# Recurrent gates on two pairs of PSUM banks, and the squared decay from ScalarE's Exp

### Which function is being tuned?

```python
def rg_lru(x, h_prev, w_a, b_a, w_i, b_i, lam):
    r = jax.nn.sigmoid(block_diag(x, w_a, b_a).astype(jnp.float32))
    i = jax.nn.sigmoid(block_diag(x, w_i, b_i).astype(jnp.float32))
    log_a = -LRU_C * r * jax.nn.softplus(-lam.astype(jnp.float32))
    a = jnp.exp(log_a)
    mult = jnp.sqrt(-jnp.expm1(2.0 * log_a))
    bterm = mult * i * x.astype(jnp.float32)
    ...
    h = A * h_prev.astype(jnp.float32)[:, None] + Bc

def layer(...):
    xn = rmsnorm(x, g_mix)
    u_lru, y_lru, q, k, v, gates = jnp.split(xn @ w_in, IN_SPLITS, axis=-1)
    xc, lru_conv_new = causal_dwconv(u_lru, lru_conv_prev, w_lconv, b_lconv)
    h, lru_h_new = rg_lru(xc, lru_h_prev, w_a, b_a, w_i, b_i, lam)
    br_lru = (h * jax.nn.gelu(y_lru)) @ w_br_lru
    ...
    x = x + (g[:, :, 0] * br_lru + g[:, :, 1] * br_attn) @ w_out
    gate_pre, up = jnp.split(rmsnorm(x, g_ffn) @ w_up, [D_FF], axis=-1)
    gc, ffn_conv_new = causal_dwconv(gate_pre, ffn_conv_prev, w_fconv, b_fconv)
    x = x + (jax.nn.gelu(gc) * up) @ w_down
```

### What was edited?

The gate products of chunk (j, n) go to PSUM banks 7 and 1, or 5 and 6, in turn, where they all went to 5 and 6. PE therefore waits for the gates' reading of the chunk before the last, not of the last. Banks 7 and 1 have other users, so the first gate product also waits for the earlier batches of bank 1, and a later batch of that bank for the gates. The squared decay is `exp(2 * log_a)`, made by ACT from the same input as the decay with a third column of constants, in place of GpSimd's product (and of DVE's, for the last block). GpSimd's two masking products stay and wait for the decay alone.

```diff
-        lamc = main.put("lamc", [P, 2, KT])
+        lamc = main.put("lamc", [P, 3, KT])
...
+        def gate_banks(j, n):
+            return (5, 6) if (3 * j + n) % 2 else (7, 1)
...
                 a = FA[j % 3]
-                if j < KT - 1:
-                    pool.wait_ge(r_a, j + 1)
-                    if j > 1:
-                        pool.wait_ge(r_b, j - 1)
-                    G.tensor_tensor(SQ[j % 2][:, :], a[:, :], a[:, :], ALU.mult).then_inc(r_sq, 1)
-
-                pool.wait_ge(r_sq, j + 1)
+                pool.wait_ge(r_a, j + 1)
                 G.tensor_tensor(a[:, 0:SEQ:OWN], a[:, 0:SEQ:OWN], V("starts", 0, NCORES), ALU.mult)
...
+                elif (kind, t) == ("bra", 3):
+                    pe.wait_ge(ri_out, 3 * KT - 1)
...
                 if 3 * j + n == 0:
                     pe.wait_ge(s_wab, 16)
                     pe.wait_ge(a_out, GROUPS)
-                else:
-                    pe.wait_ge(ri_out, 3 * j + n)
+                    pe.wait_ge(batch_out, FIRST["bra"])
+                elif 3 * j + n > 1:
+                    pe.wait_ge(ri_out, 3 * j + n - 1)
...
-                        last = mm(bank[5 + m][to, 0:cn], wab[of, j, m, :], XC[j % 2][of, c0:c0 + cn], start=True, stop=True)
+                        last = mm(bank[gate_banks(j, n)[m]][to, 0:cn], wab[of, j, m, :], XC[j % 2][of, c0:c0 + cn], start=True, stop=True)
...
+                r_bank, i_bank = (bank[b] for b in gate_banks(j, n))
...
                 A(TH[:, :], FA[j % 3][:, :], ACT.Tanh, bias=lamc[:, 0, j:j + 1], scale=lamc[:, 0, j:j + 1])
+                if j > 1:
+                    act.wait_ge(r_b, j - 1)
+                A(SQ[j % 2][:, :], FA[j % 3][:, :], ACT.Exp, bias=lamc[:, 2, j:j + 1], scale=lamc[:, 2, j:j + 1]).then_inc(r_sq, 1)
                 A(FA[j % 3][:, :], FA[j % 3][:, :], ACT.Exp, bias=lamc[:, 1, j:j + 1], scale=lamc[:, 1, j:j + 1]).then_inc(r_a, 1)
...
-                D.tensor_scalar(lamc[:, 1, :], ac, -4.0, None, ALU.mult).then_inc(s_lamc, 1)
+                D.tensor_scalar(lamc[:, 1, :], ac, -4.0, None, ALU.mult)
+                D.tensor_scalar(lamc[:, 2, :], ac, -8.0, None, ALU.mult).then_inc(s_lamc, 1)
...
             def one_minus(j):
-                if j == KT - 1:
-
-                    dve.wait_ge(r_a, j + 1)
-                    D.tensor_tensor(SQ[j % 2][:, :], FA[j % 3][:, :], FA[j % 3][:, :], ALU.mult).then_inc(r_sq, 1)
                 dve.wait_ge(r_sq, j + 1)
```

More of the change, by code:

```diff
@@ L759, in gates_out @@
                     act.wait_ge(s_out, 16 * 3)
-                A(FA[j % 3][:, ck], bank[5][:, 0:cn], ACT.Tanh, bias=halfb[:, 2 * KT + j:2 * KT + j + 1], scale=0.5)
+                r_bank, i_bank = (bank[b] for b in gate_banks(j, n))
+                A(FA[j % 3][:, ck], r_bank[:, 0:cn], ACT.Tanh, bias=halfb[:, 2 * KT + j:2 * KT + j + 1], scale=0.5)
                 for e in range(2):
                     here, there = slice(HD * e, HD * e + HD), slice(HD - HD * e, P - HD * e)
-                    last = A(FI[j % 3][here, ck], bank[6][there, 0:cn], ACT.Tanh, bias=halfb[there, 3 * KT + j:3 * KT + j + 1], scale=0.5)
+                    last = A(FI[j % 3][here, ck], i_bank[there, 0:cn], ACT.Tanh, bias=halfb[there, 3 * KT + j:3 * KT + j + 1], scale=0.5)
                 last.then_inc(ri_out, 1)
```

### What does the profiler show before the change?

One profiled execution on the slowest core, in us unless ns is written; L12 is line 12 of the kernel. 1 busy time (PEld: TensorE's weight loads), 2 busy tenths in 40 slices (PEclk: granted clock), 3 DMA queues, 4 the chain that ended last, 5 costly groups with the idle time before them and its releaser, 6 DMA issues.

```text
span 490.8 us, 8454 instructions; the slowest of 8 cores (479.5 to 490.8 us)
## 1 busy us (share of the span) xinstructions
PE 454.1 (93%) x3168; PEld 426.0 (87%) x3168; DVE 262.6 (54%) x447; ACT 178.7 (36%) x290; POOL 76.6 (16%) x48
## 2 busy tenths in 40 slices
PE   2989999979999985988879897999999999999998
PEld 2979998969988874867758697999999999999997
DVE  2378678887635688988989876123323323330000
ACT  2233442636636785585674761011211011110000
POOL 0002320235301251332423201020000000000000
PEclk9988889878999999789888989888888888888889
DMA  7999994623600111010110697885786878787100
GB/s 216 312 339 319 318 317 139 220 85 130 172 7 38 45 44 43 1 43 6 40 44 0 200 314 271 288 259 197 274 243 232 253 227 245 235 242 232 48 17 13
DMA packets 25815, 81.80 MB, mean 167 GB/s; under 512 B 2956, under 2 KB 7216, under 8 KB 25776
## 3 DMA queue, kind: packets, MB, share of 16 engines
q1 hardware_dynamic: 25440, 80.73, 51.7%
q10 hardware_dynamic: 336, 0.53, 0.3%
HBM read 80.09 MB, written 1.16 MB: 166 GB/s over the span
## 4 chain that ended last, share of the span: by engine, by line
PE 72%; DVE 10%; ACT 7%; issue 5%; DMA 4%; SPq 1%; DVEq 0%; ACTq 0%
PE banks L458 47%; PE banks L510 16%; DMA w<-W 4%; PE banks L474 3%; PE banks L633 2%; DVE FI L1054 2%; ACT SQ L778 2%; DVE XC L1026 1%; ACT L760 1%; DVE SQ L1043 1%; DVE XC L1024 1%; ACT FI L763 1%; ACT w_hi L672 1%; DVE x_raw L940 1%; PE banks L549 1%
## 5 line engine op out<-in xcount | busy, mean ns | idle before, releaser
L458 PE MATMUL banks<-hg,w 128*128 128x134 f32 (+1 forms) x720 | 99.8, 312 | 0.0
L458 PEld LDWEIGHTS banks<-hg,w 128*128 128x128 f32 x720 | 99.7, 222 | 0.0
L458 PEld LDWEIGHTS banks<-xg,w 128*128 128x128 f32 x512 | 73.1, 223 | 14.0 <-issue 13.3
L458 PE MATMUL banks<-xg,w 128*128 128x136 f32 x512 | 75.1, 315 | 10.8 <-DMA w<-W 10.8
L510 PE MATMUL banks<-x_hi,w_hi 128*128 128x352 f32 (+1 forms) x208 | 73.8, 355 | 0.0
L510 PE MATMUL banks<-x_lo,w_hi 128*128 128x352 f32 (+1 forms) x208 | 70.8, 340 | 0.0
L510 PE MATMUL banks<-x_hi,w_lo 128*128 128x352 f32 (+1 forms) x208 | 70.6, 339 | 0.0
L510 PEld LDWEIGHTS banks<-x_hi,w_hi 128*128 128x128 f32 x208 | 42.2, 203 | 13.1 <-issue 13.0
L458 PE MATMUL banks<-act_f,w 128*128 128x134 f32 x384 | 50.8, 303 | 0.0
L458 PEld LDWEIGHTS banks<-act_f,w 128*128 128x128 f32 x384 | 50.8, 215 | 0.0
L394 POOL TENSOR_TENSOR w_lo<-w,w_hi 128x1024 fp32r<-128x1024 f32 x12 | 30.3, 2528 | 127.0 <-ACT w_hi L672 127.0
(11 more groups left out here) (169 smaller groups left out, 595.0 us busy)
## 6 DMA issues: line engine op xcount, KB each, us to landing
w<-W SPq DMA_DIRECT2D x140, 512.0 KB, 5.4
x_raw<-x SPq DMA_DIRECT2D x2, 1408.0 KB, 16.5
x_raw<-x SPq DMA_DIRECT2D x1, 1424.0 KB, 17.7
xq<-xq SPq DMA_DIRECT2D x1, 544.0 KB, 5.7
wab<-wab SPq DMA_DIRECT2D x1, 512.0 KB, 12.9
o_y<-y_sb SPq DMA_DIRECT2D x2, 201.0 KB
o_k<-kn ACTq DMA_DIRECT2D x1, 356.0 KB
vec<-vecs SPq DMA_DIRECT2D x1, 336.0 KB, 12.5
```

What stands on the lines that cost most here:

```text
L458: last = mm(out, w[:, k * P:(k + 1) * P], rhs, start=kk == 0, stop=kk == parts * KT - 1)
```

### What were the times without the change?

| | before |
|---|---|
| median of 3 runs | 493.57 us |
| the profiled execution | 492.35 us |
| its span, slowest core (core 4) | 490.8 us |
| spans of the eight cores | 479.5 to 490.8 us |
| mean granted TensorE clock, core 4 | 0.866 |
| PE busy | 454.1 us (93%) |
| DVE busy | 262.6 us (54%) |
| ACT busy | 178.7 us (36%) |
| POOL (GpSimd) busy | 76.6 us (16%) |
| chain that ended last | PE 72%, DVE 10%, ACT 7%, issue 5%, DMA 4% |

### What was expected?

The prediction took the DVE and ACT loop to bound the recurrent stage. Its terms, 9 + 1.3 - 1.5, gave about 9 us saved, so 485 us, range 481 to 491 (faster 0.87, same 0.06, slower 0.07).

### What happened to the run time?

Run time went down by 2.4%.

The changed kernel took 482.04 us (median of 6 runs, 480.13 to 482.88) against 492.94 us before (6 runs, 491.40 to 493.89): 0.976 of the time, 95% interval 0.973 to 0.979. That is 2.4% faster, some 11 us.

A forecast was written before the change was run, and what follows sets the result against it.

The forecast's parts named there:

- the loop of DVE and ACT sets the pace: Recurrent stage, about 143 to 302 us: DVE is at work through nearly the whole turn of about 19.5 us.
- the second pair of banks lets PE past its wait for ACT only to wait elsewhere: Gate products in the recurrence: PE then waits for GpSimd's split of the weights; little gain expected from this by itself.
- GpSimd's square holds up DVE: Recurrence: VectorE stands still beside GpSimd's product, or the reverse; some 1.5 us lost in about six turns, 9 us.
- the last turn saves the 1.26 us of DVE's own square: Last turn: VectorE makes the square on the path to the end; 1.26 us goes, entered as 1.3 in the sum.
- ACT's eight Exps of 1.26 us are hidden: Recurrence: ACT idles over 3 us each turn before its root, so the added Exps should be hidden in the loop.
- The masks left on GpSimd: Recurrence: two small masks now meet DVE's scan, costing 0.2 to 0.3 us a turn, 1.5 us in all.
- a denser PE would be granted a lower clock: FFN after the recurrence: the end moves with the stage, less a little if PE's clock is lowered.

### Why the prediction came out right

The kernel became 10.9 us faster because GpSimd no longer makes the square, a product of 1060 columns, at the moment when DVE (VectorE) runs the instructions that set the pace of the recurrence. A turn below is the time from one of DVE's products with ACT's root to the next; there are eight blocks and so seven turns.

It was argued that in the recurrence the loop of DVE and ACT sets the pace, not PE. It does: with ACT's square DVE was held up for some 1.5 us less per turn and the turns became that much shorter, 19.5 to 18.0 us. PE's clock had no say in it: with a granted clock of 0.81 from 180 to 220 us the turns were 18.0 us, and with 0.95 as well.

It was argued that the second pair of banks lets PE past its wait for ACT only to wait elsewhere. In the changed kernel this wait (15.8 us) is gone, and PE waits 7.5 us for GpSimd's split of the weights and 5.4 us for the convolution. With the second pair of banks alone, the square left on GpSimd, the turns stayed at 19.5 us and the kernel took 492.19 us against 494.64, 0.5% less, and where that lies was not found. With ACT's square alone, on one pair of banks, the seven turns were as short as with both (109.69 us against 109.53).

It was argued that GpSimd's square holds up DVE for about 1.5 us a turn, 9 us in all. This is the main cause of the measured outcome. The scan took 3.93 us where GpSimd's product of 1060 columns began just before it, and 2.37 where it did not; where the scan came first, GpSimd's product took 4.06 us instead of 1.97 and DVE's next instruction, of 130 columns, 1.72 instead of 0.29. In the first turn it was a predicated copy of 36 columns that took 1.94 us instead of 0.20. Putting a product of 1024 columns back on GpSimd that serves nothing, with everything else of the change kept, took the 130-column product to 2.15 us, the first four turns to some 19.86 and the kernel to 494.38 us, against 494.64 for the kernel before on that chip. So it is the time on GpSimd that cost, not the wait for the square. The first six turns gave 1.75, 1.58, 1.56, 1.45, 1.55 and 1.01 us, 8.9 us together. The sixth gave 1.01 of the 1.43 us that its product of 130 columns became shorter by; DVE stood 0.46 us ahead of its next convolution there, and the trace does not show for what. This case shows a block by turns, one engine standing until the other's instruction is over, and not two engines that both run slower: GpSimd's product that began at 257.20 was over at 259.17, and the scan that began at 257.47 was over 2.23 us after that, about its own length. The Trainium skill, "SBUF — State Buffer", section "Who interferes with whom", says the same of a VectorE instruction with two SBUF inputs beside a GpSimd instruction that reads SBUF: the second to issue blocks until the first is through. The traces of scan and product agree with that rule.

It was argued that the last turn saves the 1.26 us of DVE's own square. The last turn became 1.37 us shorter (10.77 to 9.40). There the Exp for the square stands on the path, but in the place of the decay's own Exp, which now runs beside DVE.

It was argued that ACT's eight Exps of 1.26 us are hidden in its wait before the root. ACT still waits 20.5 us there in eight blocks (25.8 in eight before), and in the first five turns what DVE's instructions became shorter by, 1.4 to 1.7 us, came off the turn in full.

Two terms were mis-sized, both to the careful side. The masks left on GpSimd were put at 0.2 to 0.3 us a turn, 1.5 in all. They cost the turns nothing: in the first five they start inside the scan, wait it out (1.53 us instead of 0.21), and DVE's next products still take 0.29 and 0.16 us. And the stretch ahead of the first turn was left out: GpSimd's square of the first block held up a copy of 36 columns on DVE, 1.70 us against 0.20, on all eight cores. On the slowest cores of the two profiles the first product with the root comes 1.30 us earlier (177.49 to 176.19), and by the median of the eight cores 0.7 us; other things, the clock among them, move it as well. With these two the sum for the slowest cores is 8.9 + 1.4 + 1.3, 11.6 us, against 9 as forecast and 10.9 measured by the medians.

It was feared that a denser PE would be granted a lower clock afterwards. In the profiles of before and after the MLP ran at 0.81 both times, 291 and 292 products in 40 us on the slowest cores. Behind the recurrence as a whole the clock moved both ways, from 0.86 to 0.84 on core 0 and from 0.82 to 0.85 on core 2, so the loss that was feared is not shown. It is not excluded either: on another chip the changed kernel had more executions with cores at the low clock than the kernel before, and its median was 476.80 us against 465.14, though at equal clock its cores were 12.2 us shorter (449.1 against 461.3 at 0.95 and more).

### What carries over to other kernels?

Where an engine sets the pace and one of its instructions is now long and now short for the same shape, look at what GpSimd runs at that moment: the lengths of both, side by side, show who stands for whom. A cheap instruction on an idle GpSimd can cost the length of its overlap with VectorE, and moving it to ScalarE pays even if ScalarE then does more work. A tiny instruction on GpSimd that started inside a long one of VectorE cost nothing here, since it was GpSimd that waited. The changed kernel may have such a loss left, which no run here tested: five times a convolution step of VectorE takes 2.2 to 2.3 us beside GpSimd's split of the weights, and 0.46 without it.

A wait in the profile that vanishes is no gain as long as the loop that sets the pace lies elsewhere; take the period of the loop before and after. And where the time of the slowest core can be of two kinds, compare cores of the same clock before believing a median.

### What did the runs show of the hardware that was not expected?

The clock of the MLP has two kinds of stretch whatever the kernel: the granted clock is 0.81 of 2.4 GHz as the mean of a stretch, or 1.00, the upper level, with PE busy for the full 40 us in both. The lower one gives 291 products in 40 us against 350. It costs 25 to 27 us behind the recurrence (165.2 to 166.9 us against 192.1 from the last product with the root to the end, cores of one profile of the changed kernel), and up to some 30 us of a core's span where the stages ahead run at a lower clock too: in one run of the kernel before, one pair of cores had spans of 459.9 and 461.4 us and another 491.7 and 492.6.

The two cores of a pair (0 and 1, 2 and 3, and so on) mostly shared the kind, but the cores of one die did not. In a profile of the kernel with ACT's square on one pair of banks cores 0 and 1 stood at 449.8 and 452.3 us, and cores 2 and 3 of the same die at 479.2 and 478.9. Stretches of cores 1 and 2 in that profile:

```profile
340.00:380.00 40.00, 40.00 (x350) 40.00 (x349) 14.26 (x46) 5.75 (x13) 0.00 (x0) 1.00 0.92 295
...
340.00:380.00 40.00, 40.00 (x291) 40.00 (x290) 12.33 (x40) 6.58 (x14) 0.00 (x0) 0.81 0.82 251
```

The Trainium skill, "TensorE: Matmul & The Clock Gate", section "Seeing it yourself", names a limiter that takes a whole die to 13/16 of the clock, 81.2%. The level of 0.81 agrees; that a whole die goes there does not hold here, where two pairs of one die differ in the same stretch.

Which pair gets which differed from run to run of one kernel and from chip to chip. The time of the slowest core therefore jumps by more than twice what this change gained, and what decides it, and whether the kernel has a part in it, was not found. In an execution of the changed kernel on a second chip, cores 4 and 5 had 0.81 in the recurrence and 1.00 in the MLP, and cores 6 and 7 had 0.96 and 0.91 in the recurrence and 0.81 in the MLP. The turns of DVE and ACT do not feel the clock: with PE at 0.81 from 180 to 251 us (ACT's square on one pair of banks) they are 18.0 us, and 18.0 us where it is 0.95 to 0.97 (the changed kernel).
